# Down matrix as one run per partition, gate and up features taken with a step of four

## What was changed

Partition p of the down matrix's tile now holds the four neighbouring rows 4p to 4p+3, one run of 16 KB. So that the hidden features stand in the same order, column group q of the gate/up product takes the features q, q+4, q+8, ... in place of 128q to 128q+127. The moving operand's innermost step is four float32 values. Both lines are in loops that serve all experts of both stages.

```diff
                     else:
-                        sp.dma_start(wslot[b][2], one.rearrange("a (c p) n -> p (a c) n", p=P)
+                        sp.dma_start(wslot[b][2], one.rearrange("a (p c) n -> p (a c) n", p=P)
                                      ).then_inc(w_in_sem[2][b], 16)
...
                             last = nc.tensor.matmul(psum[T * q:T * (q + 1), BANK * GATE_UP:BANK * GATE_UP + 2 * QF],
                                                     xT[:, k % 2, T * (k // 2):T * (k // 2 + 1)],
-                                                    pair_of[b][:, :, k, QF * q:QF * (q + 1)],
+                                                    pair_of[b].rearrange("p m k (f q) -> p m k q f", q=4)[:, :, k, q, :],
                                                     start=k == 0, stop=k == KD - 1)
```

## What the kernel has to compute

```python
def expert_block(args):
    xe, e = args
    return (jax.nn.silu(xe @ w_gate[e]) * (xe @ w_up[e])) @ w_down[e]
# w_gate, w_up: (2, 32, 1024, 512); w_down: (2, 32, 512, 1024), float32
```

## Where the time went without the edit

| | before |
|---|---|
| median of 3 runs | 2360.97 us (2360.84 to 2364.3) |
| the profiled execution, its own time | 2360.04 us |
| its span in the profile | 2358.1 us |
| PE busy | 2077.4 us (88%) |
| DMA packets | 153173, 612.87 MB |
| L824, gate/up product | 11264 matmuls, 669.0 us busy |
| L837, down product | 5696 matmuls, 341.0 us busy |
| the expert stages, roughly | 820 to 1340 us and 1850 to 2340 us |

### Profiler output for the unedited kernel

How to read it: one execution, slowest core, us unless ns; L and a number is a source line. 1 busy time by engine, 2 the same in 40 slices (tenths; PEclk the granted TensorE clock), 3 DMA queues, 4 the chain that set the end, 5 groups by cost and what they waited for, 6 DMA issues and landing times. The chain is left out here.

```text
span 2358.1 us, 53125 instructions
## 1 busy us (share of the span) xinstructions
PE 2077.4 (88%) x21322; PEld 1168.1 (50%) x21323; DVE 709.1 (30%) x1540; ACT 436.3 (19%) x1309; POOL 460.9 (20%) x754
## 2 busy tenths in 40 slices
PE   6999999999978498999899976999939999999982
PEld 2444555555545255555455543444535555555541
DVE  1345555555554411111111115143241111111113
ACT  2223233233332011111111112021001111111110
POOL 1000000000000133443334430000013344434321
PEclk9999999999989699999999997999959999999996
DMA  9656556455402689999999407000075979999995
GB/s 323 229 199 237 210 207 223 178 188 187 164 24 97 245 336 413 417 412 409 397 415 367 182 32 312 0 3 33 30 304 228 396 297 401 419 413 412 409 407 239
DMA packets 153173, 612.87 MB, mean 260 GB/s; under 512 B 20392, under 2 KB 22656, under 8 KB 134672
## 3 DMA queue, kind: packets, MB, share of 16 engines
q1 hardware_dynamic: 129072, 572.18, 61.7%
q0 software_dynamic: 18272, 33.98, 4.0%
q10 hardware_dynamic: 5760, 5.75, 0.7%
HBM read 589.52 MB, written 36.97 MB: 266 GB/s over the span
## 5 line engine op out<-in xcount | busy, mean ns | idle before, releaser
L824 PE MATMUL psum<-arena 128*32 128x256 f32 x11264 | 669.0, 391 | 55.7 <-issue 40.9
L824 PEld LDWEIGHTS psum<-arena 128*32 128x32 f32 x11264 | 374.0, 113 | 299.0 <-issue 110.5
L670 PE MATMUL psum<-arena 128*128 128x512 f32 x1024 | 458.3, 601 | 1.8 <-DVE arena L1173 0.9
L837 PE MATMUL psum<-arena 128*32 128x256 f32 x5696 | 341.0, 379 | 1.2 <-ACT arena L1101 1.2
L1490 DVE TENSOR_TENSOR arena<-arena,psum 128x128 f32<-128x128 f32 x176 | 50.6, 288 | 926.9 <-ACT arena L1098 926.9
L670 PEld LDWEIGHTS psum<-arena 128*128 128x128 f32 x1024 | 193.2, 193 | 224.0 <-issue 223.5
L837 PEld LDWEIGHTS psum<-arena 128*32 128x32 f32 x5696 | 192.9, 110 | 115.5 <-ACT arena L1101 1.6
L1599 POOL DMA_INDIRECT arena<-normed,gather_now x182 | 190.6, 1047 | 146.7 <-POOL gather_now L1595 144.7
L1577 POOL MEMSET scatter_now<- 128x1 int32 x4 | 0.3, 102 | 1091.7 <-DVEq L358 1091.7
L1611 POOL DMA_INDIRECT expert_out<-arena,scatter_now x178 | 182.2, 1023 | 145.4 <-POOL scatter_now L1608 136.2
L595 PE MATMUL psum<-const,arena 128*128 128x128 f32 x664 | 125.9, 302 | 68.0 <-DVE arena L1483 32.6
(11 more groups left out here) (157 smaller groups left out, 1373.9 us busy)
## 6 DMA issues: line engine op xcount, KB each, us to landing
arena<-in_w_gate SPq DMA_DIRECT2D x64, 2048.0 KB, 11.0
arena<-in_w_up SPq DMA_DIRECT2D x64, 2048.0 KB
arena<-in_w_down SPq DMA_DIRECT2D x64, 2048.0 KB, 11.2
arena<-in_w_qkv SPq DMA_DIRECT2D x48, 2048.0 KB, 8.2
arena<-in_w_o SPq DMA_DIRECT2D x14, 2048.0 KB, 8.0
arena<-expert_out SPq DMA_DIRECT2D x16, 1024.0 KB, 10.1
arena<-in_x SPq DMA_DIRECT2D x4, 1024.0 KB, 10.3
normed<-arena ACTq DMA_DIRECT2D x8, 512.0 KB, 7.3
```

What stands on the lines that cost most here:

```text
L670: last = nc.tensor.matmul(product_bank(unit), src[:, c, :], w_ring[loaded % RING][:, c, :], start=c == 0, stop=c == KD - 1)
L824: last = nc.tensor.matmul(psum[T * q:T * (q + 1), BANK * GATE_UP:BANK * GATE_UP + 2 * QF], xT[:, k % 2, T * (k // 2):T * (k // 2 + 1)], pa ...
L837: last = nc.tensor.matmul(psum[T * q:T * (q + 1), BANK * DOWN:BANK * DOWN + QW], hiddenT[:, T * c:T * (c + 1)], wslot[b][2][:, c, QW * q:Q ...
```

## Measured

The edit cost 25.5% of the run time.

| | before | after |
|---|---|---|
| median | 2361.81 us (4 runs, 2360.84 to 2364.3) | 2960.88 us (4 runs, 2956.7 to 2963.39) |
| ratio, 95% interval | | 1.2549 (1.2528 to 1.257) |
| span of the profiled execution | 2358.1 us | 2959.0 us |
| PE busy | 2077.4 us | 2722.8 us |
| DMA packets | 153173 | 128597 |

The kernel became 25% slower. The engines run the same instructions in the same numbers, and the first gate/up product starts at 825.1 us instead of 822.5. Before, the two expert stages ran from 822.5 to 1402.3 us and from 1768.8 to 2313.2 us. They take 310 and 288 us more, 598 of the 601 us by which the span grew.

What follows compares the result with a forecast made beforehand. Weight stream and TensorE were taken as nearly balanced in the expert stages, the stream setting the pace in starved stretches. The load's 18 x 0.3 = 5 us off 2361, with the strided read at nil, gave 2356 us, range 2340 to 2410.

Steps and rivals of the forecast that it cites:

- The step that failed: Gate/up product, both expert stages: the moving operand's 16-byte step keeps 3.66 us for 64 matmuls, so costs nil; taken as likeliest.
- The rival: Gate/up product: strided read feeds TensorE more slowly; 10% more of 669.0 us adds 67 us, about 2410 us; slower: 0.35.
- a doubled read: Gate/up product's strided moving operand taking twice as long: far over 2800 us, outside the range; no chance of its own.
- The load: Down matrix load, both expert stages: 0.3 us less at each of about 18 starved experts, 5 us off the end.
- Balance: Expert stages: weight stream and TensorE nearly balanced; TensorE busy 96.03 us of 100 in one window, 85.09 where the stream paces.

## Afterwards

### Why the prediction was wrong

It said 2356 us with a range of 2340 to 2410 us; 2960.88 us were measured, 1.2549 times the kernel before.

**The step that failed: "at an unchanged rate of 3.66 us for 64 matmuls the cost is nil, and I take this as likeliest."** With the new order of features the moving operand of the gate/up product goes through SBUF in steps of 16 bytes, and the 64 matmuls of a tile then take 7.43 to 7.59 us, mostly 7.50. That is the main cause and, within the error, the only one: with the step alone and the load as before the kernel took 1.2501 times as long, and one tile fewer in that run accounts for the difference to 1.2549. The group's busy time rose by 648.7 us, from 669.0 to 1317.7 us. About 34 us of it came back as idle time before that product that is no longer there (55.7 against 21.3 us), and some 10 us more before the transposes; what is left agrees with the 601 us by which the span grew.

**Why the step costs, as far as the runs show it.** Every time measured fits a stream of moving data that is fed with one 16-byte piece of SBUF per 1.77 ns. Float32 without a step takes four elements from a piece, and the array, with 0.85 ns an element, is the limit. At 8 bytes two elements come from a piece, 0.89 ns each, and the two rates are all but equal (64 matmuls took 3.83 to 3.92 us instead of 3.66). At 12 bytes the product took 2.94 us instead of 1.91 us; at 16 bytes each element needs a piece of its own and the rate is half; at 32 bytes it is no worse. It isn't that the four column groups share pieces (on rows of their own they were as slow), nor that there are four of them (a single stream through the whole array went from 111.5 to 232.0 us), nor the DMA traffic (7.45 us at a DMA share of 0.04, 7.47 us where it was 0.86). TensorE's clock doesn't show in it: with the step four matmuls took 0.45 us at 1.2 GHz and at 2.4 GHz, and a first tile that began with 2.1 us at 1.2 GHz took 7.45 us, the next one, all at 2.4 GHz, 7.50 us. Without the step four took 0.43 us at 1.2 GHz, and a tile 6.36 us with 5.5 us of it at that level and then 3.66 us.

The page "SBUF — State Buffer" of the Trainium skill, in its section "Door 1: The DMA port swizzle (why [64,N] ≈ [32,N])", speaks of 16-byte cachelines of which a stream needs at least two hits each to keep full bandwidth. The trace agrees: two hits (8 bytes) nearly kept the rate, one hit halved it. The sentence behind it gives 4 float32 elements as how far one can stride for free. Here a step of 4 elements was not free, 7.50 against 3.66 us, and the measurement decides.

**The rival was named, but its price was wrong.** The prediction held that a strided read might feed TensorE more slowly, took 10% as the case (2410 us) without a row for that size, and mentioned a doubled read only as "far over 2800 us", outside the range. A doubled read is what came, and it cost 601 us. The 669.0 us of that product were the largest group in the profile, on an engine busy 83 to 97 us of every 100 from 900 to 1300 and from 1800 to 2300 us; with so large a stake, a case that no row rules out belongs in the range, or the range is not one.

**The load: right in kind, about half in size.** The prediction gave it 5 us for both stages, as 18 starved experts (ones for which TensorE waits for the weight stream) times 0.3 us. With the single run per partition in the second stage alone, and the tile counts unchanged, the kernel took 0.9981 (0.9967 to 0.9995) of the time before, 4.5 us less. With it in both stages, and the read without a step, the first stage took 572.1 instead of 579.8 us; left as before it took 579.4 us in another kernel. The 0.3 us per expert were about right: from 880 to 1210 us the time from one gate load's issue to the next, over 20 experts, fell from 16.42 to 16.12 us. (The step that ends with the down matrix landing fell by more in the most starved part, from 5.64 to 5.20 us, but a load lands some 11 us after its issue, with two under way, and its neighbours took part of that back.) In the second stage it fell from 16.49 to 16.27 us over 17 experts. What was too low is the count of 18: the stream set the pace for some 37 experts, and 20 x 0.30 + 17 x 0.22 gives 9.7 us. That sum is an estimate; no run measured both stages with the routing unchanged.

**Balance: right.** It said that the stream sets the pace in some stretches and TensorE in the others. That is why the doubled product reached the end almost in full: only the idle time of the starved stretches could take some of it up. And in the changed kernel the stream is all but off the path, with a DMA share of 0.55 to 0.77 in four stretches (before, it was 1.01 from 1000 to 1200 us), so the better load brings nothing there that could be measured (1.2549 with it; 1.2501 without it and with one tile fewer, which is worth 0.4%).

### What to carry to other kernels

Moving a permutation out of a DMA pattern into TensorE's moving operand is not free: count the 16-byte pieces that the operand touches for each column, and with float32 keep to neighbouring elements, or at most every second one. Before such a change ask which engine carries the new pattern and how much of its busy time runs through it: here a few microseconds of transfer were to be won and 669 us of product were staked. The same product at two granted clocks, where a trace happens to hold both, tells whether the array or its feed is the limit.

### What the runs showed of the hardware that was not expected

- A moving stream of float32 with a step of 16 or 32 bytes ran at 1.77 ns per element, whether it had the whole array (512 columns) or was one of four side by side; without a step an element took 0.85 to 0.89 ns. The four streams each had this rate for themselves.
- The stepped read did not slow at the lower level of TensorE's clock: 7.45 us for 64 matmuls with the first 2.1 us at 1.2 GHz, 7.50 us with none. At 1.2 GHz a step of 8 bytes cost nothing either: 6.39 us for a first tile mostly at that level, 6.36 us without a step.
- A 2 MB load whose partitions take one run of 16 KB instead of four runs of 4 KB shortened the step between issues that ends with its landing from 5.64 to 5.20 us in a stretch with a DMA share of 1.00 to 1.01, and the whole round of three loads, of which one is changed, by 0.30 us (20 rounds). It landed in 7.7 instead of 8.1 us from its issue where the engines had time to spare.
